# Last tile of a decoder trunk: down projection, final norm and store in two column halves, and one logarithm's hold removed

### What does this kernel compute?

```python
def rmsnorm(x, g):
    return x * lax.rsqrt(jnp.mean(x * x, axis=-1, keepdims=True) + EPS) * g

def conv_ffn(x, w_up, conv_w, conv_b, w_down):        # 1024 -> 2 * 2816 -> 1024
    u = causal_dwconv(x @ w_up, conv_w, conv_b)       # width 3
    return (silu(u[..., :D_FF]) * u[..., D_FF:]) @ w_down

for i in range(2):
    x = x + mixer[i](rmsnorm(x, mix_norm[i]), ...)
    x = x + conv_ffn(rmsnorm(x, ffn_norm[i]), ...)
return rmsnorm(x, final_norm)
```

### Which lines change?

The last group's down projections of the fifth tile are issued for columns up to MID (1852) and then for those from MID on, 204 columns each; norm and stores follow for each half. The two halves use banks 3 and 2 for the norm, and the down projections five banks rather than six. The second half keeps its scale factors in the buffer of `acc`. The logarithm of the fourth tile's final norm no longer names the last SiLU's output as something it reads. The products and stores of both halves are put behind all else in the program.

```diff
--- before.py
+++ after.py
@@ -27,6 +27,7 @@
 SC_GROUPS = [(0, 4), (4, 8)]
 TILES = [(4, 415), (415, 826), (826, 1237), (1237, 1648), (1648, 2056)]
 XB = 413
+MID = (TILES[4][0] + TILES[4][1]) // 2
 
 V_G = 0
 V_HN = 40
@@ -283,7 +284,7 @@
                 run("sp", h)
 
 
-CUTS = sorted(set([0, 2, XW] + [264 + 256 * i for i in range(8)] + [a for a, _ in TILES]))
+CUTS = sorted(set([0, 2, XW] + [264 + 256 * i for i in range(8)] + [a for a, _ in TILES] + [MID]))
 
 
 def xkeys(c0, c1, kcs=range(KC)):
@@ -905,15 +906,18 @@
         nx = dict(sq=None, rstd=None, db=0)
         POOLK = (0, 2, 4)
 
-        def norm_tile(k, gcol, xnkeys, final=False):
+        def norm_tile(k, gcol, xnkeys, final=False, part=None):
             a, b = TILES[k]
+            if part is not None:
+                a, b = (a, MID) if part == 0 else (MID, b)
             if final:
                 a = max(a, HALO)
             elif k == 0:
                 a -= 2
             n = b - a
             off = 0 if (k == 0 or final) else 2
-            sq2, rst, acc = nx["sq"], nx["rstd"], nx["acc"]
+            sq2, rst, acc = nx["sq"], nx["rstd"] if part != 1 else nx["acc"], nx["acc"]
+            rkey = "nrstd" if part != 1 else "nacc"
             tail = final and k == 4 or nx["pe"]
             last = KC - 1
             wide, wkey = (banks[nx["bank"]()], "B%d" % nx["bank"]()) if nx["act"] else (rst, "nrstd")
@@ -943,10 +947,10 @@
                     MM(banks[bk][:, 0:n], invd_bf[:], sq2[b2][:, 0:n], True, True, ["nsq%d" % b2, "invd"], ["B%d" % bk])
                 if nx["act"]:
                     B = banks[bk][:, 0:n]
-                    hold = ["sg%d" % ((upc[0] - 1) % 2)] if final and k == 3 else []
+                    hold = []
                     ACT(B, B, AF.Ln, ["B%d" % bk] + hold, ["B%d" % bk], bias=EPS)
                     if final:
-                        ACT(rst[:, 0:n], B, AF.Exp, ["B%d" % bk], ["nrstd"], scale=-0.5, glue=True)
+                        ACT(rst[:, 0:n], B, AF.Exp, ["B%d" % bk], [rkey], scale=-0.5, glue=True)
                     ACT(B, B, AF.Exp, ["B%d" % bk], ["B%d" % bk], scale=-0.5, glue=True)
                     return
                 ACT(rst[:, 0:n], banks[bk][:, 0:n], AF.Ln, ["B%d" % bk], ["nrstd"], bias=EPS)
@@ -961,7 +965,7 @@
                     P.lbl = "normT_ap(%d)" % k
                     rk = xkeys(a, b, [kc])
                     if final and kc in POOLK:
-                        TT(X[:, kc, a:b], X[:, kc, a:b], rst[:, 0:n], ALU.mult, rk + ["nrstd"], rk, eng="pool")
+                        TT(X[:, kc, a:b], X[:, kc, a:b], rst[:, 0:n], ALU.mult, rk + [rkey], rk, eng="pool")
                         return
                     if final:
                         o, wk = X[:, kc, a:b], rk
@@ -1240,16 +1244,20 @@
         ubank = [0]
         pend = []
 
-        def down_list(i, k):
+        def down_list(i, k, part=None):
             pi, gi = seqg[i]
             kind, layer, grp = phases[pi]
             o0, o1 = TILES[k]
+            s0 = 0
+            if part is not None:
+                o0, o1 = (o0, MID) if part == 0 else (MID, o1)
+                s0 = o0 - TILES[k][0]
             no = o1 - o0
             hp = (i * 5 + k) % 2
             hb, hkey = H[hp], "H%d" % hp + "_%d"
             dbk = [4, 5, 6] if kind == "ffn" else [5, 6]
             if i == len(seqg) - 1 and k > 2:
-                dbk = [4, 5, 6, 0, 1, 2, 3] if k == 3 else [4, 5, 6, 0, 1, 2]
+                dbk = [4, 5, 6, 0, 1, 2, 3] if k == 3 else [4, 5, 6, 0, 1]
             out = []
             for dc in range(8):
                 def f(dc=dc):
@@ -1258,7 +1266,7 @@
                     bk = dbk[dnc[0] % len(dbk)]
                     dnc[0] += 1
                     for j in range(w["nb"]):
-                        MM(banks[bk][:, 0:no], w["down"][:, j, dc * 128:(dc + 1) * 128], hb[j][:, 0:no], j == 0, j == w["nb"] - 1,
+                        MM(banks[bk][:, 0:no], w["down"][:, j, dc * 128:(dc + 1) * 128], hb[j][:, s0:s0 + no], j == 0, j == w["nb"] - 1,
                            ["wd%d" % i, hkey % j], ["B%d" % bk])
                     xk = xkeys(o0, o1, [dc])
                     P.boost = nx["db"]
@@ -1309,20 +1317,25 @@
                     pend.extend(dl)
                     prevdl = []
         nx["db"] = 400
-        for f in prevdl:
-            f()
-        while preq or dnq or postq:
-            utick()
-            while dnq:
-                dnq.pop(0)()
-        nx["bank"] = lambda: 3
-        pre, fin, post = norm_tile(4, GC[3], [], True)
-        P.boost = 400
-        for f in pre:
-            f()
-        P.boost = 450
-        fin()
-        for f in post:
+        posts = []
+        for part in range(2):
+            for f in down_list(len(seqg) - 1, 4, part):
+                f()
+            if part == 0:
+                while preq or dnq or postq:
+                    utick()
+                    while dnq:
+                        dnq.pop(0)()
+            nx["bank"] = lambda part=part: 3 - part
+            pre, fin, post = norm_tile(4, GC[3], [], True, part)
+            P.boost = 400
+            for f in pre:
+                f()
+            P.boost = 450
+            fin()
+            P.boost = 0
+            posts += post
+        for f in posts:
             f()
         P.emit(final_waits=["yout"])
     nc._knames = P.names
```

### What did one profiled run look like?

How to read it: one execution, slowest core, us unless ns; L and a number is a source line. 1 busy time by engine, 2 the same in 40 slices (tenths; PEclk the granted TensorE clock), 3 DMA queues, 4 the chain that set the end, 5 groups by cost and what they waited for, 6 DMA issues and landing times.

```text
span 1574.8 us, 30018 instructions; the slowest of 8 cores (1569.2 to 1574.8 us)
## 1 busy us (share of the span) xinstructions
PE 1532.1 (97%) x9961; PEld 920.4 (58%) x9961; DVE 1174.3 (75%) x2276; ACT 808.1 (51%) x1626; POOL 405.2 (26%) x447
## 2 busy tenths in 40 slices
PE   6998999999999999999999999999999999999996
PEld 3566787886555555555555555555555555555553
DVE  4547776666898777878788755588887788878786
ACT  4437766557654443535476322345653444444676
POOL 3220030000523222212345200222421222222464
PEclk9999999999999999999999999999999999999998
DMA  9990000005701600800700520610600500800115
GB/s 147 189 216 2 2 2 1 2 2 82 115 7 22 100 1 2 121 1 1 108 1 1 68 41 1 96 26 1 92 10 1 86 16 1 120 1 1 42 45 129
DMA packets 51736, 74.86 MB, mean 48 GB/s; under 512 B 1408, under 2 KB 39808, under 8 KB 51584
## 3 DMA queue, kind: packets, MB, share of 16 engines
q0 software_dynamic: 37248, 55.61, 23.7%
q1 hardware_dynamic: 14336, 17.33, 4.4%
HBM read 120.16 MB, written 8.39 MB: 82 GB/s over the span
## 4 chain that ended last, share of the span: by engine, by line
PE 93%; DVE 2%; ACT 2%; issue 1%; DMA 1%; POOL 0%; DVEq 0%; ACTq 0%; POOLq 0%
PE B L337 92%; ACT SC L353 1%; PE B L341 1%; DMA RA<-l_w_in 1%; DVE CX L367 1%; DVE SC L367 1%; DVE SC L357 0%; DVE X L357 0%; ACT L353 0%; ACT B L353 0%; DVE X L367 0%; ACT RA L353 0%; DVE RA L357 0%; POOL X L374 0%; POOL RA L374 0%
## 5 line engine op out<-in xcount | busy, mean ns | idle before, releaser
L337 PE MATMUL B<-CX,RA 128*128 128x413 bf16 (+3 forms) x5760 | 987.7, 324 | 8.2 <-DVE SC L367 3.5
L337 PEld LDWEIGHTS B<-CX,RA 128*128 128x128 bf16 x5760 | 559.0, 98 | 384.7 <-issue 17.8
L367 DVE SCALAR_TENSOR_TENSOR SC<-B,vecs,SC 128x411 f32<-128x411 f32 (+1 forms) x880 | 551.9, 643 | 78.2 <-ACT SC L353 40.5
L353 ACT ACTIVATE SC<-B,vecs 128x411 f32<-128x411 f32 (+2 forms) x448 | 308.8, 693 | 420.0 <-PE B L337 416.9
L357 POOL TENSOR_TENSOR SC<-SC 128x411 bf16<-128x411 bf16 (+8 forms) x339 | 322.7, 955 | 691.7 <-ACT SC L353 382.6
L337 PE MATMUL B<-SC,RA 128*128 128x411 bf16 (+3 forms) x2372 | 425.2, 328 | 0.0
L357 DVE TENSOR_TENSOR X<-X,B 128x411 f32<-128x411 f32 (+3 forms) x436 | 250.4, 582 | 107.0 <-PE B L337 102.5
L337 PEld LDWEIGHTS B<-SC,RA 128*128 128x128 bf16 x2372 | 230.5, 98 | 162.7 <-issue 0.7
L353 ACT ACTIVATE SC<-SC 128x411 bf16<-128x411 f32 (+9 forms) x485 | 195.8, 417 | 51.9 <-DVE SC L367 40.4
L353 ACT ACTIVATE SC<-B 128x512 bf16<-128x512 f32 (+8 forms) x128 | 67.3, 526 | 156.8 <-PE B L337 152.4
L353 ACT ACTIVATE SC<-X 128x411 bf16<-128x411 f32 (+7 forms) x168 | 95.8, 589 | 47.4 <-DVE X L357 28.5
(11 more groups left out here) (73 smaller groups left out, 684.3 us busy)
## 6 DMA issues: line engine op xcount, KB each, us to landing
RA<-l_w_up POOLq DMA_DIRECT2D x10, 1536.0 KB, 20.0
RA<-l_w_down POOLq DMA_DIRECT2D x5, 1536.0 KB, 32.1
RA<-l_w_in POOLq DMA_DIRECT2D x7, 1024.0 KB, 17.3
X<-xm SPq DMA_DIRECT2D x7, 1024.0 KB, 17.7
RA<-l_w_up POOLq DMA_DIRECT2D x4, 1280.0 KB, 17.6
RA<-l_w_in POOLq DMA_DIRECT2D x2, 2048.0 KB, 37.3
X<-xp POOLq DMA_DIRECT2D x7, 512.0 KB, 12.6
y<-X SPq DMA_DIRECT2D x2, 1644.0 KB, 9.0
```

Source lines behind the costliest of these rows:

```text
L337: P.add("pe", lambda e: e.matmul(out, lhsT=lhsT, rhs=rhs, start=start, stop=stop), reads, writes, cost=cost or max(0.026, free(out) / 2400.0))
L353: P.add("act", lambda e: e.activation(out=out, in_=in_, func=func, **kw), reads, writes, cost=cost, table=table, glue=glue)
L367: P.add("dve", lambda e: e.scalar_tensor_tensor(out=out, in0=in0, scalar=scalar, in1=in1, op0=op0, op1=op1), reads, writes, cost=0.16 + 0. ...
```

### How long did it take before?

| what | value |
|---|---|
| time, median of 3 | 1576.34 us |
| time of the profiled execution | 1576.36 us |
| its span on the slowest core | 1574.8 us |
| TensorE matmul busy | 1532.1 us (97%) |
| VectorE, ScalarE, GpSimd busy | 1174.3, 808.1, 405.2 us |
| share of TensorE in the chain that ended last | 93% |
| y stores of the last two tiles, each issue | 411.0 KB and 408.0 KB |

### What did the forecast say?

The start of the stores was taken to bound the last 25 us. Matmuls adding 1.7 us and a shorter last chain (products save about 1.4) cancel; earlier stores leave 2 us gained: 1574.2 us, range 1570.8 to 1578.0.

### Did it help?

New time over old: 1.0035, so close to no change.

The changed kernel takes 1581.64 us (median) against 1575.79 us for the kernel before on the same chip: ratio 1.0035, 95% interval 1.0024 to 1.0045. It is slower by 5.9 us, and outside the predicted range. (Some executions of nearly every kernel here, the one before too, are far longer because one die's clock is held down; ratios and intervals leave those out.) The median for the kernel before is now of six executions, the first three of which gave the 1576.34 us of the table further up.

What follows compares the result with a forecast made beforehand.

Steps and rivals of the forecast that it cites:

- The end is set by when the stores can begin.: Last 25 us: fourth and fifth tiles' stores share one queue, 3.36 MB, 12.8 us of DMA time; their start sets the end.
- smaller rows move less well: Last tile's stores: a reservation against filling idle DMA time with part of 1.67 MB (6.4 us); no size of its own.
- The first half is normed and stored while TensorE does the second.: Last tile: halving lets stores start earlier; with the other terms, 2 us gained in all.
- The 96 half-width matmuls cost 1.7 us more.: Last down projections on TensorE: 9.0 us become 9.0 to 12.3, put at 1.7 more, cancelled by the shorter last chain.
- The logarithm can slip ahead of the last SiLU: Fourth tile's norm without the hold: SiLU and last H block some 3 us late, TensorE stalls, 1580 us; slower got 0.17.
- The fourth tile's stores did come forward: Tail: the early logarithm brings the fourth tile's stores forward, their products having started only at 1559.41 us; no gain stated.

### Why was the prediction wrong?

The forecast was a gain of 2 us; the change lost 5.9 us, 1575.79 to 1581.64. The main cause is two delays to the same last landing of a store, each of which sets the end without the other: a SiLU held up behind a logarithm, because the hold (the fourth tile's logarithm waiting for the last SiLU) was taken out, and store rows half as long. With both undone, and down projections and norm still in halves, the kernel takes 1575.94 us (ratio to before 1.0003), so they are the whole loss. With only the stores at full width again it takes 1579.64 us, with only the hold put back 1580.28 us. Taken off in one order, the short rows give back 2.0 us and the SiLU 3.7; in the other, the hold gives back 1.4 us and the rows 4.3. The 3.7 and 4.3 us are clear of the spread, the 1.4 and 2.0 us are not: their intervals overlap that of the changed kernel. There is no single split: the two delays overlap, and the later end counts.

- **The end is set by when the stores can begin.** Half right. It is also set by how fast they go. The rows of a store went from 1632 to 816 bytes, and the last stores from 291 to 174 GB/s with the DMA engines as busy as before; over all cores a row of half the bytes took about as long, 74 to 87 ns against 73 to 94. In the kernel before, cutting the last stores by columns, with nothing else changed, cost 5.3 us (1580.91 us); cutting them into as many pieces along the feature blocks, rows at full length, cost nothing (1575.22 and 1575.54 us). The prediction said that "smaller rows move less well" and gave it no number of its own, only a net gain of 2 us: this is the term of its sum that was mis-sized. Alone it cost 5.3 us, more than the gain that it was set against. The trace before had the packet count, 2176 for 3.36 MB at 94 ns each (12.8 us times 16 engines); the question to ask was whether that time goes with bytes or with packets. In the last 10 us after, a packet took 82 ns (62.8% of 160 us for 1224) and carried half as much.
- The Trainium skill, page "DMA: Bandwidth & Descriptors", section "Specifications", gives 512 bytes as the least transfer at line rate. Here rows of 816 bytes, above that, moved 174 to 196 GB/s in the last stretches where rows of 1632 bytes moved 262 to 291, all in a tail in which eight cores store at once; the measurement decides.
- **The first half is normed and stored while TensorE does the second.** Wrong. In the trace after, VectorE's products of the first half begin at 1564.82 us, 0.29 us after its last add of the second half at 1564.53: the half's logarithm needs its own table load (1561.82 us) and its last exponential ends at 1564.30. The first store of that half was issued 0.9 us after the second half's last matmul. With the hold in place the first half's logarithm is done earlier, but VectorE still takes all adds and the fourth tile's products ahead of the half's products, and that store comes 2.2 us after the last matmul. So the overlap that the change was to buy does not exist. With the hold back and the rows whole, which also gives up any early store, the halved matmuls and norm were worth nothing (ratio 1.0003); what an early store of whole rows is worth stays open.
- **The 96 half-width matmuls cost 1.7 us more.** The term was too large for what it named and blind to what it cost. At full clock 32 of them took 2.96 us, 0.0925 us each: 96 are 8.9 us, against 8.5 us of the 48 they replace at the 0.177 us each of that stretch before (39 in 6.89 us), 0.4 us more. But the banks that can be filled before the last block of H is ready now hold 2.3 us of work and no longer 5.3 us. Even with SiLU on time (hold put back) TensorE stood still for 0.69, 0.96 and 0.27 us, the granted clock then fell to 0.50 on six of eight cores, and the down projections ended 13.2 us after the last up projection, not 8.6.
- **"The logarithm can slip ahead of the last SiLU": this rival was right, and its odds were wrong.** It was named as the strongest way to slower, at 1580 us, yet slower got 17%. What it describes, the late SiLU in the halved program, measured 1579.64 us with the rows whole. It happened on every core: last product of H 7.4 instead of 3.9 us after the last up projection, 3.5 us late where "some 3 us" was said, TensorE idle for 4.4 us and then at half clock. It was no matter of chance. The order is fixed when the program is built, from estimates; the profile before showed ScalarE idle for 0.96 us ahead of that SiLU, and the logarithm's input, one matmul by 1551.05 us, ready before it. The scheduler, which takes what is ready, put the logarithm into that gap in all three kernels built without the hold, on every core. Taking out the hold alone costs 2.7 us (1578.24 us).
- The Trainium skill, page "ScalarE: Activation LUTs", section "What ACT_TABLE_LOAD costs", gives about 1283 ns for a load and about 1380 ns of draining for each switch of set. The loads here agree, 1.28 us each; no separate drain is seen, since the load at 1552.16 us begins 0.01 us after the exponential that started at 1551.65 and took 0.50 us.
- **The fourth tile's stores did come forward**, as the prediction said they would: its VectorE products start 4.4 instead of 9.2 us after the last up projection (1552.25 against 1547.86, 1559.41 against 1550.18). That shortens the queue for the last stores, and with the hold out alone only 4.6 us pass between the last product and the end, not 8.1. Here that pays for part of the late SiLU and not for all of it: the last products there end 5.2 us later, the kernel 2.7 us later.

### What carries over to other kernels?

Before a store is split along its contiguous dimension, take time per packet and bytes per packet from the trace: where the store queue sets the end, rows of half the length can cost more than an early start brings (here 4.3 to 5.3 us against a hoped-for 2); splitting along the other dimension cost nothing here. A dependency that looks redundant may be all that keeps a greedy scheduler from an early table switch: look for idle time of ScalarE ahead of the last user of the old table, and for a ready user of the new one. Halving tiles also halves the work that a fixed number of PSUM banks can hold in front of a wait (here, with one bank fewer as well, from 5.3 to 2.3 us).

### What was not expected of the hardware?

The same program met two clocks. With the hold put back and full-width stores, all cores have the same gaps on TensorE (0.69, 0.96 and 0.27 us), yet core 4's granted clock fell and core 5's did not. The two stretches after the gaps on core 4, then those on core 5, whose up projections end some 1.4 us earlier (columns: stretch and its length; busy time of PE, PEld, DVE, ACT, POOL; TensorE clock; DMA share; GB/s):

```profile
1554.00:1556.00 2.00, 2.00 (x14) 1.78 (x14) 1.25 (x5) 1.58 (x5) 1.57 (x2) 0.52 0.00 0
1556.00:1558.00 2.00, 2.00 (x17) 1.85 (x15) 0.73 (x2) 0.38 (x2) 1.07 (x2) 0.63 0.00 0
```

```profile
1552.00:1554.00 2.00, 1.73 (x21) 1.55 (x19) 1.92 (x7) 1.82 (x6) 1.02 (x2) 1.00 0.00 0
1554.00:1556.00 2.00, 2.00 (x26) 2.00 (x24) 1.51 (x5) 1.67 (x5) 1.62 (x2) 1.00 0.00 0
```

Core 4 does 14 matmuls in a busy 2 us where core 5 does 26, and its down projections end 13.2 us after the last up projection instead of 11.6: 1.6 us for the clock alone. On five of the eight cores (0, 1, 3, 4 and 6) the clock fell after these gaps, each under 1 us, and on three it did not; what decides between the cores was not tried.
